# Shift of the first modulation as a bias of the projections, and rope tiles moved into the attention steps

### What is the reference?

```python
def modulation(cvec, mod_w, mod_b):
    m = jax.nn.silu(cvec) @ mod_w + mod_b
    return [t[:, None, :] for t in jnp.split(m, 6, axis=-1)]

def trunk_layer(x, mods, l, ...):
    shift1, scale1, gate1, shift2, scale2, gate2 = mods
    h = rmsnorm(x, g_pre_mix[l]) * (1.0 + scale1) + shift1
    z = h @ w_in[l]
    q, k, v, lx, lg = jnp.split(z, [...], axis=-1)
    attn = latent_attention(rope_2d(q), rope_2d(k), v, ctx_k, ctx_v, attn_sink[l])   # or context_attention(q, k, v, sink)
    xc = centred_conv(lx, conv_w[l], conv_b[l])          # 4 taps
    a, u = rglru_coeffs(xc, ...)                         # for each direction: two gates, exp, sqrt
    hs, hl = lru_scan(a, u, h0, reverse)                 # h = a * h + u over the tokens
    lru = (hs_f + hs_b) * jax.nn.gelu(lg)
    mix = jnp.concatenate([attn, lru], axis=-1) @ w_out[l]
    x = x + gate1 * rmsnorm(mix, g_post_mix[l])
    h2 = rmsnorm(x, g_pre_mlp[l]) * (1.0 + scale2) + shift2
    f = jnp.square(jax.nn.relu(h2 @ mlp_w_up[l])) @ mlp_w_down[l]
    return x + gate2 * rmsnorm(f, g_post_mlp[l]), k, v, jnp.stack([hl_f, hl_b], axis=1)
```

### What does the change do?

Only scale1 is applied when hT is written. The shift goes through the weights instead: VectorE spreads it to SHB (in two halves, a bf16 value and its remainder), TensorE multiplies it by the weights of lx, kv, q and lg, and the products are added as a bias, by ScalarE for lx and lg (BIAS), by one more matmul with a tile of ones for the rope and kv tiles (ROWB, ONES). The scale blocks 2 and 3 are loaded first and asked for after the first half of x; wlx comes next, then blocks 0 and 1. The tables of rope are asked for once wlx is there. Six rope tiles are made before attention (ROPE) and four in steps 0, 1, 2 and 7 (RP_AT; VectorE and GpSimd take each one step later), with a fourth buffer for them. The lists of recurrence, modulation, norm, transposes and output tiles get new steps, and the projections take turns in six PSUM banks. pool_rope and dve_rope take their tile from ROPE and their buffer from ROPE_BUF.

```diff
-MOD_BUF = [0, 1, 2, 3, 4, 5, 6, 7, 5, 6, 7, 5]
-MODW_USE = [1, 1, 1, 1, 1, 1, 1, 1, 2, 2, 2, 3]
+MOD_BUF = [4, 8, 0, 1, 5, 4, 7, 6, 5, 6, 7, 5]
+MODW_USE = [1, 1, 1, 1, 1, 2, 1, 1, 2, 2, 2, 3]
+ROPE = [(0, 0), (1, 0)] + [(th, jj) for th in range(2) for jj in range(1, 5)]
+ROPE_BUF = [0, 1, 2, 0, 1, 2, 3, 2, 3, 2]
+RP_AT = {0: 6, 1: 7, 2: 8, 7: 9}
+RP_DVE = {t + 1: j for t, j in RP_AT.items()}
+NORM_OFF = 6
+MIXT_OFF = 12
+MIXC_OFF = 14
 MB_IDX = {4: 0, 5: 1, 10: 2, 11: 3}
...
@@ -55,26 +64,23 @@
 PV_AT = {LAST[m // 2] + 2 + 4 * (m % 2) + c: (m, c) for m in range(16) for c in range(4)}
-NORM_AT = {LAST[m // 2] + 7 + 4 * (m % 2): m for m in range(16)}
-MIXT_AT = {LAST[i] + 13: i for i in range(8)}
-MIXC_AT = {LAST[i] + 14: i for i in range(8)}
-NSTEP = NU + 15
-LRU_AT = {"lx0": -24, "lx1": -22, "edges": -20, "conv0": -19, "tap0": -17, "tap1": -15, "tap2": -13, "xcb": -12,
-          "gate0": 0, "gate1": 2, "a0": 4, "a1": 5, "gate2": 5, "a2": 6, "gate3": 7, "sqrt": 9, "ux": 10, "u": 12, "scan0": 14, "scan1": 16, "sum": 17}
+NORM_AT = {LAST[m // 2] + NORM_OFF + 4 * (m % 2): m for m in range(16)}
+MIXT_AT = {LAST[i] + MIXT_OFF: i for i in range(8)}
+MIXC_AT = {LAST[i] + MIXC_OFF: i for i in range(8)}
+NSTEP = NU + MIXC_OFF + 1
+BASE = {1: 7, 2: 32, 3: 47}
+LRU_AT = {'lx0': -23, 'lx1': -22, 'edges': -21, 'conv0': -20, 'tap0': -15, 'tap1': -15, 'tap2': -13, 'xcb': -19, 'gate0': 1, 'gate1': 2, 'a0': 4, 'a1': 8, 'gate2': 4, 'a2': 7, 'gate3': 9, 'sqrt': 12, 'ux': 11, 'u': 11, 'scan0': 13, 'scan1': 17, 'sum': 15}
 STEPS = [[] for _ in range(NSTEP)]
 for _what, _off in LRU_AT.items():
     for _c in range(1 if _off >= 0 else 2, 4):
-        STEPS[20 * (_c - 1) + 4 + _off].append((_what, _c))
-MOD_AT = {2: 4, 4: 5, 20: 6, 26: 7, 34: 8, 40: 9, 48: 10, 54: 11}
-PRE = [("lx", n) for n in range(4)] + [("rp", j) for j in range(5)] + [("kv", t) for t in range(8)] + [("gate", n) for n in range(8)]
-for _m in range(8):
-    PRE.append(("lg", _m))
-    if _m < 5:
-        PRE.append(("rp", 5 + _m))
+        STEPS[BASE[_c] + _off].append((_what, _c))
+MOD_AT = {6: 4, 10: 5, 19: 6, 26: 7, 38: 8, 43: 9, 49: 10, 53: 11}
+MOD_DVE = {t + 1: n for t, n in MOD_AT.items()}
+PRE = [("lx", n) for n in range(4)] + [("rp", j) for j in range(2)] + [("kv", t) for t in range(8)] + [("gate", n) for n in range(8)] + [("rp", j) for j in range(2, 6)] + [("lg", m) for m in range(8)]
 GEN = []
...
@@ -83,13 +89,15 @@
             GEN += [("gate", 8 * _c + 2 * int(_what[4])), ("gate", 8 * _c + 2 * int(_what[4]) + 1)]
         if _what in ("lx0", "lx1"):
             GEN.append(("lx", 2 * _c + int(_what[2])))
+    if _t in RP_AT:
+        GEN.append(("rp", RP_AT[_t]))
     if _t in MOD_AT:
         GEN.append(("mod", MOD_AT[_t]))
...
-BEFORE = {b: a for a, b in zip(PRE, PRE[8:])}
+BEFORE = {b: a for a, b in zip(PRE, PRE[6:])}
 BEFORE.update({b: a for a, b in zip(GEN, GEN[2:])})
...
@@ -210,7 +219,10 @@
         A32 = carve(XA, 32768, 8192, BF16)
         A48 = carve(XA, 49152, 8192, BF16)
         STG23 = STG[:, 2:4, :].bitcast(BF16).rearrange("p a n -> p (a n)")
-        MODW = [carve(XB, i * 8192, 8192, BF16) for i in range(4)] + [RDH[0], A32, A48, carve(XB, 48320, 8192, BF16)]
+        MODW = [carve(XB, i * 8192, 8192, BF16) for i in range(4)] + [RDH[0], A32, A48, carve(XB, 48320, 8192, BF16), RDH[1]]
+        ROWB = carve(XA, 58368, 1536, BF16)
+        ONES = carve(XA, 61952, 1024, BF16)
+        SHB = HB[:, 1, :].rearrange("p (k n) -> p k n", k=8)
         hT = RC
         h2T = RC
...
@@ -319,15 +332,29 @@
                 ins = pe.matmul(out, lhsT=wt[:, k, col:col + 128], rhs=hT[:, k, th * 512:(th + 1) * 512], start=k == 0, stop=k == 7)
             ins.then_inc(done, 1)
+        def pe_bias_cols(pe, wt, b, col):
+            for m in range(4):
+                for k in range(8):
+                    ins = pe.matmul(bank(b)[:, col + 2 * m:col + 2 * m + 2], lhsT=wt[:, k, m * 128:(m + 1) * 128], rhs=SHB[:, k, 63:65], start=k == 0, stop=k == 7)
+            ins.then_inc(b_mm, 1)
+        def pe_bias_row(pe, wt, b, n):
+            for k in range(8):
+                ins = pe.matmul(bank(b)[:, 0:n], lhsT=SHB[:, k, :], rhs=wt[:, k, 0:n], start=k == 0, stop=k == 7)
+            ins.then_inc(b_mm, 1)
         def pe_rp(pe, j):
-            th, jj = j // 5, j % 5
-            b = BANK[("rp", j)]
+            th, jj = ROPE[j]
+            out = bank(BANK[("rp", j)])
+            wt, col, row = (wkv, 0, 0) if jj == 0 else (wq, (jj - 1) * 128, 256 + (jj - 1) * 128)
             pe_before(pe, ("rp", j))
-            if jj == 0:
-                pe_proj(pe, bank(b), wkv, 0, th, rp_mm)
-            else:
-                pe_proj(pe, bank(b), wq, (jj - 1) * 128, th, rp_mm)
+            for k in range(8):
+                pe.matmul(out, lhsT=wt[:, k, col:col + 128], rhs=hT[:, k, th * 512:(th + 1) * 512], start=k == 0, stop=False)
+            pe.wait_ge(bias_ok, 2 if jj == 0 else 3)
+            pe.matmul(out, lhsT=ROWB[:, row:row + 128], rhs=ONES, start=False, stop=True).then_inc(rp_mm, 1)
         def pe_lx(pe, c, th):
...
@@ -350,6 +377,8 @@
             if k >= 4:
                 pe.wait_ge(p_ok, k - 2)
+            if k == 38:
+                pe.wait_ge(rp_out, 10)
             m, col, slot, ctx = UNITS[k]
             i = m // 2
...
@@ -415,38 +444,50 @@
                 pe_xT(pe, q)
             pe.wait_ge(silu_ok, 1)
             pe.wait_ge(kctx_ok, 2)
-            for n in range(4):
+            for n in (2, 3):
                 pe_gemc(pe, n)
             for q in range(7, 16):
                 pe_xT(pe, q)
-            pe.wait_ge(a_hTa, 8)
-            pe.wait_ge(a_hTd, 8)
+            pe.wait_ge(a_hTa, 4)
+            pe.wait_ge(a_hTd, 5)
             pe.wait_ge(d_wlx, 16)
             for n in range(4):
+                if n == 1:
+                    pe.wait_ge(a_hTa, 8)
+                    pe.wait_ge(a_hTd, 8)
                 pe_lx(pe, n // 2, n % 2)
+            for n in (0, 1):
+                pe_gemc(pe, n)
+            pe.wait_ge(sh_ok, 3)
+            pe_bias_cols(pe, wlx, 7, 16)
             pe.wait_ge(d_wkv, 16)
-            pe.wait_ge(d_wq, 16)
-            for j in range(5):
+            pe_bias_row(pe, wkv, 6, 256)
+            pe.wait_ge(ones_ok, 1)
+            for j in range(2):
                 pe_rp(pe, j)
             for t in range(NTT):
                 pe_before(pe, ("kv", t))
                 for k in range(8):
-                    ins = pe.matmul(bank(BANK[("kv", t)])[:, 0:256], lhsT=hT[:, k, t * 128:(t + 1) * 128], rhs=wkv[:, k, 0:256], start=k == 0, stop=k == 7)
-                ins.then_inc(kv_mm, 1)
+                    pe.matmul(bank(BANK[("kv", t)])[:, 0:256], lhsT=hT[:, k, t * 128:(t + 1) * 128], rhs=wkv[:, k, 0:256], start=k == 0, stop=False)
+                pe.matmul(bank(BANK[("kv", t)])[:, 0:256], lhsT=ONES[:, 0:128], rhs=ROWB[:, 0:256], start=False, stop=True).then_inc(kv_mm, 1)
+            pe.wait_ge(d_wq, 16)
+            pe.wait_ge(bias_ok, 1)
+            pe_bias_row(pe, wq, 7, 512)
             pe.wait_ge(d_gatew, 16)
             for r in range(4):
                 pe_gates(pe, 0, r)
+            for j in range(2, 6):
+                pe_rp(pe, j)
             pe.wait_ge(d_wlg, 16)
+            pe_bias_cols(pe, wlg, 6, 0)
             for m in range(8):
                 pe_lg(pe, m)
-                if m < 5:
-                    pe_rp(pe, 5 + m)
             pe.wait_ge(d_ident, 16)
             pe.wait_ge(d_masks, 16)
             pe.wait_ge(glg_ok, 8)
-            pe.wait_ge(rp_out, 10)
+            pe.wait_ge(rp_out, 6)
             pe.wait_ge(silub_ok, 8)
             pe.wait_ge(v_cp, 8)
             pe.wait_ge(kv_cp, 8)
@@ -458,26 +499,28 @@
                     pe_S(pe, t + 2)
                 if t in PV_AT:
                     pe_PV(pe, *PV_AT[t])
+                if t in MIXT_AT:
+                    pe_mixT(pe, MIXT_AT[t])
                 for what, c in STEPS[t]:
                     if what[:4] == "gate":
                         pe_gates(pe, c, int(what[4]))
                     if what in ("lx0", "lx1"):
                         pe_lx(pe, c, int(what[2]))
+                if t in RP_AT:
+                    pe_rp(pe, RP_AT[t])
                 if t in MOD_AT:
                     pe_before(pe, ("mod", MOD_AT[t]))
                     if 6 <= MOD_AT[t] < 10:
                         pe_gemc2(pe, MOD_AT[t], BANK[("mod", MOD_AT[t])])
                     else:
                         pe_gemv(pe, MOD_AT[t], BANK[("mod", MOD_AT[t])])
-                if t in MIXT_AT:
-                    pe_mixT(pe, MIXT_AT[t])
-                if t == NU + 1:
+                if t == 80:
                     pe.wait_ge(d_wout, 16)
                     pe.wait_ge(p_ok, NU)
                     pe.wait_ge(mixl_ok, 4)
                     pe.wait_ge(mixc_ok, 2)
                     pe_out(pe, 0)
-                if t == NU + 7:
+                if t == 85:
                     pe.wait_ge(mixa_ok, 15)
```

(140 more changed lines are left out.)

12 lines of the change are left out of this document (5 added, 7 removed).

### Where does the old version spend its time?

One profiled execution on the slowest core, in us unless ns is written; L12 is line 12 of the kernel. 1 busy time (PEld: TensorE's weight loads), 2 busy tenths in 40 slices (PEclk: granted clock), 3 DMA queues, 4 the chain that ended last, 5 costly groups with the idle time before them and its releaser, 6 DMA issues.

```text
span 493.5 us, 6799 instructions; the slowest of 8 cores (488.7 to 493.5 us)
## 1 busy us (share of the span) xinstructions
PE 397.8 (81%) x2315; PEld 197.2 (40%) x2315; DVE 219.3 (44%) x304; ACT 214.1 (43%) x404; POOL 80.5 (16%) x76
## 2 busy tenths in 40 slices
PE   0231599988657587686988999999998999999995
PEld 0221547333224243343453644444443444444442
DVE  0320429997865863833877533334442101222222
ACT  4720323865877969743875433333331110011111
POOL 0240017795405121040001001010000000000000
PEclk9975599999859658659999999999999999999999
DMA  7999999800699995432999900999902022222121
GB/s 183 315 154 171 163 194 170 182 1 2 102 167 178 239 198 101 86 59 48 298 198 220 184 21 0 157 161 166 195 6 85 1 85 86 86 86 83 47 84 43
DMA packets 14097, 61.76 MB, mean 125 GB/s; under 512 B 2384, under 2 KB 4976, under 8 KB 9456
## 3 DMA queue, kind: packets, MB, share of 16 engines
q0 software_dynamic: 5728, 35.88, 44.0%
q1 hardware_dynamic: 8336, 25.45, 15.8%
HBM read 87.75 MB, written 9.45 MB: 197 GB/s over the span
## 4 chain that ended last, share of the span: by engine, by line
PE 67%; DMA 10%; ACT 9%; issue 6%; DVE 4%; POOL 3%; SPq 0%; ACTq 0%; DVEq 0%; POOLq 0%
PE ps L531 22%; PE ps L516 22%; DMA XB<-mod_w_p 6%; PE ps L319 6%; DMA RF<-x_p 3%; PE ps L394 3%; PE ps L357 2%; PE ps L363 1%; PE ps L377 1%; PE ps L435 1%; ACT RF L542 1%; PE ps L275 1%; ACT XB L569 1%; PE ps L314 1%; PE ps L347 1%
## 5 line engine op out<-in xcount | busy, mean ns | idle before, releaser
L531 PE MATMUL ps<-XB,XA 128*128 128x512 bf16 x512 | 110.7, 379 | 1.9 <-DVE XA L908 1.9
L531 PEld LDWEIGHTS ps<-XB,XA 128*128 128x128 bf16 x512 | 50.0, 98 | 62.5 <-issue 2.4
L908 DVE TENSOR_TENSOR XA<-STG 128x512 bf16<-128x512 f32 x64 | 44.2, 692 | 64.5 <-ACT STG L691 64.5
L691 ACT ACTIVATE STG<-ps 128x512 f32<-128x512 f32 x64 | 38.1, 598 | 69.5 <-PE ps L516 68.7
L516 PE MATMUL ps<-RC,RD 128*128 128x512 bf16 x256 | 55.6, 379 | 0.0
L319 PE MATMUL ps<-RC,XA 128*128 128x512 bf16 x208 | 46.1, 379 | 4.7 <-ACT XB L643 1.8
L918 DVE SCALAR_TENSOR_TENSOR STG<-ps,stat,RF 128x1024 f32<-128x1024 f32 x7 | 9.0, 1284 | 83.5 <-ACT stat L715 83.5
L711 ACT ACTIVATE STG<-ps 128x1024 bf16<-128x1024 f32 x7 | 7.2, 1025 | 87.9 <-PE ps L531 87.9
L357 PE MATMUL ps<-XA,XB 64*128 64x512 bf16 x76 | 19.3, 502 | 24.1 <-ACT RF L542 15.4
L516 PEld LDWEIGHTS ps<-RC,RD 128*128 128x128 bf16 x256 | 25.1, 98 | 30.2
L319 PEld LDWEIGHTS ps<-RC,XA 128*128 128x128 bf16 x208 | 20.0, 98 | 29.3 <-issue 6.3
(11 more groups left out here) (184 smaller groups left out, 595.8 us busy)
## 6 DMA issues: line engine op xcount, KB each, us to landing
XB<-w_down_p POOLq DMA_DIRECT2D x8, 1024.0 KB, 22.2
XB<-mod_w_p POOLq DMA_DIRECT2D x6, 1024.0 KB, 20.9
XA<-mod_w_p POOLq DMA_DIRECT2D x5, 1024.0 KB, 19.6
RD<-w_up_p POOLq DMA_DIRECT2D x4, 1024.0 KB, 18.0
STG<-x_scratch SPq DMA_DIRECT2D x8, 512.0 KB, 3.3
y<-STG SPq DMA_DIRECT2D x7, 512.0 KB, 2.6
STG<-x_p SPq DMA_DIRECT2D x1, 2048.0 KB, 11.1
RF<-x_p SPq DMA_DIRECT2D x1, 2048.0 KB, 17.2
```

The costliest lines, as they stand in the source:

```text
L531: ins = pe.matmul(PS[t % 4][:, hf * 512:(hf + 1) * 512], lhsT=actT[:, c, t * 128:(t + 1) * 128], rhs=wdn[:, c, hf * 512:(hf + 1) * 512], s ...
L691: act.activation(out=RL[n % 4], in_=bank(n % 4 if n < 12 else n % 8), func=AF.Relu).then_inc(f_relu, 1)
L908: dve.tensor_tensor(out=actT[:, c, th * 512:th * 512 + 512], in0=rl, in1=rl, op=ALU.mult).then_inc(f_act, 1)
```

### How long did it take before?

| | |
|---|---|
| median of 3 runs | 495.01 us (494.81 to 495.36) |
| span of the profiled execution, slowest core | 493.5 us |
| spans of the eight cores | 488.7 to 493.5 us, granted clock 0.908 to 0.914 |
| TensorE busy | 397.8 us, 81% |
| VectorE busy | 219.3 us, 44% |
| ScalarE busy | 214.1 us, 43% |
| GpSimd busy | 80.5 us, 16% |
| DMA packets moved | 61.76 MB, mean 125 GB/s |

### What did the forecast say?

Ahead of attention the kernel was taken as bound by loads, then TensorE with the rope tail; in attention ScalarE is fullest, in the MLP TensorE is busy. Sum: 495.0 - 14 + 4 - 1 = 484 us, range 477 to 490.

### What happened to the run time?

New time over old: 0.9907, so faster.

The changed kernel took 490.48 us (median of 4 runs, 489.79 to 490.87), the kernel before 494.91 us beside it: ratio 0.9907, 95% interval 0.9892 to 0.9922. It is faster by 0.9%, 4.4 us, where 11 us were forecast; that is clear of the noise, but less than the 2% from which a change is called faster here.

What follows compares the result with a forecast made beforehand.

Steps and rivals of the forecast that it cites:

- The lx projections start near 47: Ahead of attention: two mod_w blocks fewer before the copies save 13 us, asking earlier 4 more; lx from 63.75 to near 47.
- The shift's blocks come near 54 and the biases cost about 4 us: After lx, TensorE waits for the shift's blocks until near 54; biases cost about 4 us of small matmuls and VectorE steps.
- Four rope tiles out save 7.6 us: Ahead of attention: four rope tiles taken out save TensorE 4 x 1.89 = 7.6 us and shorten the VectorE and GpSimd tail.
- Attention starts at 101 to 102, 14 us earlier: Start of attention: expected at 101 to 102 us instead of 115.69, 14 us earlier.
- The steps pay 4 us for the rope tiles and get 1 back at the end: Attention steps: half of the four rope tiles' 7.6 us counted, 4 us more; closer last steps take 1 us off.
- The MLP only shifts: MLP: TensorE is busy 224.08 us of 231, so it only shifts in time.
- The chances: Whole kernel: chance of faster 0.92, same 0.03, slower 0.05.
- The case for slower: Early blocks lose their gain to x, TensorE's clock drops; attention only 6 us earlier, early steps lose 9: 498 us; chance 0.05.

### Why was the prediction wrong where it was?

The cause of the outcome: the change starts the first projections 19.0 us earlier, but attention only 8.2 us (113.3 to 105.1, mean of the cores), because TensorE then stands before the kv weights. They are sixth in the same load queue before and after, and land at 58.9 instead of 60.6 us. The rope tables, which the change moved back, land at 58.5 and would hold VectorE next. The steps behind that (in which attention runs with the recurrence, the later modulation blocks and now four rope tiles) lose as well: from ScalarE's first exp of attention, which came 8.0 us earlier, to the first matmul of the MLP the kernel takes 3.2 us more (144.9 to 148.1). So the MLP starts 4.9 us earlier, and the median time is 490.5 us, 4.4 less; 484 were forecast.

- "The lx projections start near 47." They started at 42.7 on the slowest core, 21 us earlier where 17 were forecast. The surplus is the rope tables' doing: in the changed kernel with only the tables asked for at the start again, lx started 3.3 us later (46.0 instead of 42.7, mean of the cores). Of the 19.0 us by that mean, 15.7 are left for the scale blocks, near the forecast.
- "The shift's blocks come near 54 and the biases cost about 4 us." The last block's product was at 54.4. With the shift left out, attention started 3.3 to 4.6 us earlier. Right.
- "Four rope tiles out save 7.6 us." With all ten tiles ahead of attention, it started 7.8 us later. Right for the tiles, but the stretch did not shrink by as much, as the next step shows.
- "Attention starts at 101 to 102, 14 us earlier." This is the step that failed. Its own terms, 17 us from lx and 7.6 from the tiles less 4 for the biases, make 20.6 and not 14, and the prediction names no reason for what it takes off. What it left out is the landing of the later weights: it went from the earlier lx straight to attention. Before, the first rope tile ran 7.7 us after the kv weights had landed (68.3 and 60.6). So no more than those 7.7 us and the 1.8 by which the load itself moved could be won there, less 1.9 us for a product of the bias in between: 7.6, and 7.5 came out. From the first rope tile to attention it took 45.0 us before and 44.3 after, though TensorE had four rope tiles fewer. By TensorE's rows the bias and ones matmuls take 4.8 us there (0.22 us in each of 6 rope tiles, 0.11 in each of 8 kv tiles, 1.73 and 0.85 for the products of q and lg), and the first tile at half clock 1.5. But with all bias work left out the stretch was only 2.4 us shorter (41.8), and 40.8 with the shift in hT. So the rows of TensorE alone do not make up its length; before, GpSimd's rope work ended last ahead of attention. What else takes the saving is open.
- The proof of the two floors: in a kernel without the shift, putting its two blocks behind the other weights moved the kv projections 12.5 us forward and attention 1.0, because the rope tables still landed at 58.5 and VectorE's chain starts with them. With the tables early as well, attention started 5.0 us earlier still, at 96.4, and the kernel took 0.966 of the time before. That is 10.5 us earlier than in the changed kernel on the same chip, of which leaving out the shift gave about 4. With only the tables early the changed kernel took 492.1 us, without that edit 492.2. So taking away one of the two floors gives next to nothing.
- "The steps pay 4 us for the rope tiles and get 1 back at the end." The rope tiles cost 3.2 us, near enough. The sum of 3 was met (3.2) by luck, since two larger terms cancel. First to last exp took 101.1 us before and 108.4 after; with no rope tile in the steps it was still 105.2, so the new list itself is 4.1 us longer. And from the last exp to the MLP it took 43.8 us before and 39.7 after, 4.1 back where 1 was forecast. With the last steps put back alone, that stretch took 46.3 us, 6.6 more, and the kernel was 0.4% slower than before. The list loses its time between steps 34 and 60 (32.7 us before, 45.0 to 46.1 in all kernels with the new offsets of the recurrence, which say at what step each piece of it runs). With the old offsets put back alone that stretch took 36.7 us, but the one from the first exp to step 34 took 68.7 instead of 49.6, and the kernel was 0.2% slower than before.
- "The MLP only shifts." It did: 4.9 us earlier at its first matmul, 4.8 at the first matmul of its second half.
- The chances: 0.92 was given to a faster kernel and 0.03 to one that stays the same. With 2% as the bound between them, 0.9% is the second.
- The case for slower had the early blocks lose their gain to x and TensorE lose its clock in the pause, so that attention starts only 6 us earlier and its early steps lose 9. The start of attention, 8.2 us earlier, came nearer to this case than to the forecast. But the early blocks kept their gain, and the steps up to 34 took 4.7 us less than before. The clock was lost once in the pause: the granted clock was 1.00 from 43 to 50 us, then TensorE was busy for 1.5 of 7 us with short products, and from 57 to 61.3 us it was 0.50. The first rope tile took 3.41 us, at 0.54 in the mean, and the next 1.89, at 1.00, which is the step between 1.2 and 2.4 GHz. The Trainium skill, "TensorE: Matmul & The Clock Gate", "What's actually happening", says that the throttled state is the default and that activity releases it; the two rows agree.

That the rope tables and GpSimd's loads compete is seen in the changed kernel with the tables early: 1 MB of tables more ahead of the scale blocks, and lx starts 3.3 us later. The Trainium skill, "DMA: Bandwidth & Descriptors", "Issuing engines are not separate DMA queues", says that transfers started by sync and GpSimd run on the same 16 DMA engines and interleave. The trace agrees: the second table, asked for on the sync queue at 40.3 us in the changed kernel, took 18.0 us to land beside GpSimd's weights.

Open is why the steps take 2.6 us more when the shift goes into hT, by which wait the new offsets lose between steps 34 and 60 and the old ones ahead of step 34, and what the kv weights give when they are loaded early and the shift is kept.

### What carries over to other kernels?

When a wait at the head of a load queue is taken away, list when each later load lands and when its first user runs: the gap between the two, and what the load itself moves, is all that can be won before the next floor, that is before the next load holds the work. Moving a small load out of the way (here the rope tables) can set a floor just behind the first, which shows only once the first is gone; so take both away in one experiment. And judge a list of steps as a whole: a piece of the old list put back alone, the recurrence's offsets or the last steps, was slower than the kernel before.
